# The small powers of the S5 weights, the samples' decayed keys and the stores at the mixer's end take other places in the order

## What was changed

- The S5 powers on VectorE become a generator in two parts. The first (two exponentials and the angle) runs ahead of the wait for the tokens' squares, the second where the whole was.
- In the input projection's odd blocks VectorE does the attention step of slot (n, 2) ahead of emptying the sample rows' product, not behind it.
- The samples' decayed keys (eight products of 64 x 512) move from GpSimd to VectorE, behind the sample tile's masked scores. The samples' queries are spread there too, and the block form of the retention queries moves from the head of tile 1 to that of tile 2.
- The samples' new states are stored from ScalarE's queue in two halves, where one store on SyncE's queue stood ahead of the attention's way out.
- The root of the head norms is taken after the third pair's softmax, not after the fourth, with an Exp of one column behind it. The norm's products on VectorE come ahead of the last pair's placing.
- The mixer no longer waits for the turned attention outputs to land. TensorE waits for them in the output projection, ahead of the samples' rows.

```diff
@@ -173,6 +173,7 @@
             return ctx.enter_context(self.nc.semaphore(name))
 
         self.w5_raw = [sem(f"w5_raw{b}") for b in range(2)]
+        self.attended = sem("attended")
         self.w5_out = [sem("w5_" + n) for n in ("fs_out", "cs_out", "a8_out")]
         self.ring_ready = [[sem(f"ring_ready{li}{r}") for r in range(RING)] for li in range(2)]
 
@@ -408,6 +409,7 @@
         st("a2", "kf", -(2 * np.pi - 6.28125), "a1")
         V.tensor_scalar(v["a2"], v["a2"], 3.1415925, -3.1415925, ALU.min, ALU.max).then_inc(self.a_ok, 1)
         exp("mag", v["x"])
+        yield
         dve.wait_ge(self.e2, 2)
         do("cs", "sh", "sh", ALU.mult)
         own.do(V.tensor_scalar(v["cs"], v["cs"], -2.0, 1.0, ALU.mult, ALU.add))
@@ -866,6 +869,8 @@
                 dve.wait_ge(g_in, 16)
                 for c in range(KC // 2, KC):
                     V.tensor_scalar(k.xT[:, c, :], k.xT[:, c, :], gcol[:, c:c + 1], None, ALU.mult).then_inc(gained_v, 1)
+                small_state = weights.vector(dve)
+                next(small_state)
                 dve.wait_ge(squares, TILES)
                 own.do(V.tensor_scalar(ss[:], ss[:], 1.0 / D, EPS, ALU.mult, ALU.add))
                 V.reciprocal(ms[:], ss[:]).then_inc(inverted, 1)
@@ -873,7 +878,7 @@
                 own.do(V.tensor_copy(rstd[64:128, 2:3], rstd[0:64, 2:3]))
                 for t in range(TILES):
                     dve.wait_ge(h_in[t], 16)
-                weights.vector(dve)
+                next(small_state)
                 dve.wait_ge(tables, 48)
                 for n in range(BLOCKS):
                     turned = n in ROTATED
@@ -891,6 +896,7 @@
                                         ).then_inc(copied[1], 1)
                     step((n, 1))
                     if n % 2:
+                        step((n, 2))
                         dve.wait_ge(done[2], n // 2 + 1)
                         for half in range(2):
                             m, rows = n - 1 + half, slice(64 * half, 64 * half + 64)
@@ -900,7 +906,6 @@
                             else:
                                 V.tensor_scalar(z[0:NS, 2, m * NB:(m + 1) * NB], zs[rows, 0:NB], rstd[rows, 2:3], None, ALU.mult
                                                 ).then_inc(copied[2], 1)
-                        step((n, 2))
 
 
 def mixer_tables(k, ctx):
@@ -962,6 +967,7 @@
         sq = z[:, 0, KA:QR].rearrange("p (h e) -> p h e", e=DV)
         so = sb("so", [P, PAIRS, HD])
         sml = sb("sml", [P, 3, PAIRS])
+        ahead = sb("ahead", [P, 1])
         msk = tmp[:, 0:512].rearrange("p (a b) -> p a b", a=2)
 
         pt = k.ps(ctx, "mix_pt", [P, 2, 512])
@@ -973,7 +979,7 @@
             "pages states own x_back "
             "blank decayed_s ss_new "
             "att decayed ocross orr kd state st_copied st_final st_stored kvm qm "
-            "qb s_scores s_scaled s_probs ps_turned ps_copied s_pv s_out s_stored s_loaded "
+            "qb s_scores s_scaled s_probs ps_turned ps_copied s_pv s_out s_stored "
             "s_masked o_ready squares osq root osil gated squared zeroed ss_stored actown").split()}
         kv_ready = [k.sem(f"mx_kv_ready{m}") for m in range(PAIRS)]
         flat_state = "h d e -> (h d) e"
@@ -995,7 +1001,7 @@
                         n = 2 * m + j
                         sp.dma_start(mix[DSEQ * n:DSEQ * (n + 1), 2, 0:512].rearrange("t (h e) -> t h e", h=H),
                                      k.d["smix"][m, NS * j:NS * (j + 1)].rearrange("(h t) e -> t h e", t=DSEQ)
-                                     ).then_inc(S["s_loaded"], 16)
+                                     ).then_inc(k.attended, 16)
 
                 for m in PAIR_ORDER:
                     if m == 2:
@@ -1012,13 +1018,8 @@
                 sp.wait_ge(S["s_pv"], 2)
                 sp.dma_start(k.h[:, 0:2, :], k.i["x_prompt"].rearrange("b (t p) d -> p (b t) d", p=P)).then_inc(S["x_back"], 16)
                 sp.dma_start(k.h[0:NS, 2, :], k.i["x_sample"].rearrange("b t d -> (b t) d")).then_inc(S["x_back"], 16)
-                sp.wait_ge(S["ss_new"], NSEQ)
-                sp.dma_start(k.o["ret_sample"][0].rearrange("n h d e -> n (h d) e")
-                             .rearrange("n (c p) e -> p n c e", p=P), ss[:]).then_inc(S["ss_stored"], 16)
                 for i, m in enumerate(PAIR_ORDER):
                     attention_leaves(i, m)
-                sp.wait_ge(S["s_loaded"], 32 * PAIRS)
-                sp.wait_ge(S["ss_stored"], 16)
                 sp.wait_ge(S["x_back"], 32)
 
             @block.gpsimd
@@ -1031,11 +1032,6 @@
                                             dk[:].unsqueeze(2).broadcast_to([P, H, DK]), ALU.mult).then_inc(S["kd"], 1)
                 nc.gpsimd.memset(qb[:], 0.0).then_inc(S["zeroed"], 1)
                 nc.gpsimd.memset(big[:], 0.0).then_inc(S["zeroed"], 1)
-                for n in range(NSEQ):
-                    nc.gpsimd.tensor_tensor(km[:, n * 512:(n + 1) * 512].rearrange("p (h d) -> p h d", h=H),
-                                            z[0:NS, 2, KR:VR].rearrange("p (h d) -> p h d", h=H),
-                                            dk_s[:, n].unsqueeze(2).broadcast_to([NS, H, DK]), ALU.mult).then_inc(S["kvm"], 1)
-
                 for t in range(TILES):
                     r = ROWS[t]
                     pool.wait_ge(S["osil"], t + 1)
@@ -1199,6 +1195,12 @@
                     own.do(nc.scalar.copy(prst[0:NS, i % 2, 2, :], pd[0:NS, i % 2, 2 * P:3 * P]))
                     act.sem_inc(S["ps_copied"], 1)
 
+                def ss_leaves(half):
+                    n = slice(NSEQ // 2 * half, NSEQ // 2 * (half + 1))
+                    act.wait_ge(S["ss_new"], NSEQ // 2 * (half + 1))
+                    act.dma_start(k.o["ret_sample"][0].rearrange("n h d e -> n (h d) e")
+                                  .rearrange("n (c p) e -> p n c e", p=P)[:, n], ss[:, n]).then_inc(S["ss_stored"], 16)
+
                 squares(0)
                 act.wait_ge(S["squared"], 1)
                 squares(1)
@@ -1216,9 +1218,14 @@
                 for i in range(1, PAIRS):
                     probs(i)
                     probs_copy(i)
-                act.wait_ge(S["osq"], 1)
-                nc.scalar.activation(nrm2[:], nrm[:], ACT.Sqrt).then_inc(S["root"], 1)
+                    if i < 3:
+                        ss_leaves(i - 1)
+                    if i == 2:
+                        act.wait_ge(S["osq"], 1)
+                        nc.scalar.activation(nrm2[:], nrm[:], ACT.Sqrt).then_inc(S["root"], 1)
+                        nc.scalar.activation(ahead[:], heads[:, 0:1], ACT.Exp)
                 act.wait_ge(S["st_stored"], 16)
+                act.wait_ge(S["ss_stored"], 32)
 
             @block.vector
             def _(dve):
@@ -1229,7 +1236,6 @@
                 dve.wait_ge(tables_ready, 16 * 8)
 
                 def sample_queries():
-                    dve.wait_ge(S["zeroed"], 2)
                     for b in range(2):
                         own.inc(V.tensor_copy(qb[64 * b:64 * b + 64].rearrange("p n (c x) -> p n c x", x=80)
                                               [:, :, :, b * DSEQ:(b + 1) * DSEQ],
@@ -1237,9 +1243,15 @@
                     own.sync()
                     dve.sem_inc(S["qb"], 1)
 
+                def sample_keys():
+                    for n in range(NSEQ):
+                        V.tensor_tensor(km[:, n * 512:(n + 1) * 512].rearrange("p (h d) -> p h d", h=H),
+                                        z[0:NS, 2, KR:VR].rearrange("p (h d) -> p h d", h=H),
+                                        dk_s[:, n].unsqueeze(2).broadcast_to([NS, H, DK]), ALU.mult).then_inc(S["kvm"], 1)
+
                 for t in range(TILES):
-                    if t == 1:
-                        sample_queries()
+                    if t == 2:
+                        dve.wait_ge(S["zeroed"], 2)
                         own.do(V.tensor_copy(big[:].rearrange("p (n x) -> p n x", x=264)[:, :, 0:256]
                                              .rearrange("p n (c y) -> p n c y", y=64)[:, :, :, 0:DSEQ],
                                              qt[:, 8:12, 256:320].rearrange("p c (n t) -> p n c t", t=DSEQ)))
@@ -1267,6 +1279,9 @@
                         dve.wait_ge(S["o_ready"], 1)
                         V.tensor_copy(o_dst, o_ps).then_inc(S["orr"], 1)
                     else:
+                        if t == 2:
+                            sample_queries()
+                            sample_keys()
                         dve.wait_ge(S["ocross"], t)
 
                         lots = [(pd[0:r], slice(0, 4))] if t == 1 else [(pd[NS * q:NS * q + NS, :, 0:2 * DV], slice(q, 4, 2))
@@ -1317,13 +1332,12 @@
                     add_state(n)
                 place(0)
                 softmax_in(2)
-                place(1)
                 dve.wait_ge(S["squared"], TILES)
                 own.do(V.tensor_scalar(nrm2[:], nrm2[:], 1.0 / DV, EPS, ALU.mult, ALU.add))
```

(15 more changed lines are left out.)

## What the kernel has to compute

```python
def _retention(q, k, v, s0):          # samples: n = 8 sequences, c = t = 8 tokens, 8 heads
    ...
    def step(s, chunk):
        qc, kc, vc = chunk
        att = jnp.einsum('nihd,njhd->nhij', qc, kc) * dmat[None]
        o = (jnp.einsum('nhij,njhe->nihe', att, vc)
             + jnp.einsum('nihd,nhde->nihe', qc * dq[None, :, :, None], s))
        s = s * dc[None, :, None, None] + jnp.einsum('njhd,njhe->nhde', kc * dk[None, :, :, None], vc)
        return s, o

def _even_mixer(xn, start, past_k, past_v, s0, w_in, w_out):
    z = xn @ w_in
    ...
    o_a = _moba_attention(q_a, k_all, v_all, start)
    o_r, s_new = _retention(q_r, k_r, v_r, s0.astype(jnp.float32))
    o_r = o_r * lax.rsqrt(jnp.mean(o_r * o_r, axis=-1, keepdims=True) + EPS)
    o_r = o_r.reshape(n, t, R_V) * jax.nn.silu(g_r.astype(jnp.float32))
    mixed = jnp.concatenate([o_a.reshape(n, t, A_W), o_r], axis=-1).astype(xn.dtype)
    return mixed @ w_out, k_a, v_a, s_new

def _s5_mixer(...):
    dt = jnp.exp(log_dt.astype(f32))[:, None]
    mag = jnp.exp(lr * dt)
    ang = li * dt
    ab_re = mag * jnp.cos(ang)
    ab_im = mag * jnp.sin(ang)
    ...
```

## Where the time went without the edit

| | |
|---|---|
| time, median of 3 runs | 1471.03 us (1469.1 to 1472.31) |
| the profiled execution's own time | 1468.94 us |
| its span, first to last instruction | 1466.8 us |
| PE (TensorE matmul) busy | 1169.9 us, 80% |
| DVE (VectorE) busy | 485.6 us, 33% |
| ACT (ScalarE) busy | 250.3 us, 17% |
| POOL (GpSimd) busy | 186.0 us, 13% |
| DMA moved | 482.83 MB, mean 329 GB/s |
| mixer stage, 206 to 269 us | DMA 230 GB/s |
| output projection and routing, 269 to 330 us | DMA 315 GB/s |
| layer 0's experts, 450 to 760 us | DMA 426 GB/s |

### Profiler output for the unedited kernel

The page is one execution under the profiler, slowest core; times in us unless marked ns, Lnnn a source line. Parts: engine busy times, 40 slices in busy tenths (PEclk is TensorE's granted clock), DMA queues, the critical chain, the costliest instruction groups (busy, mean ns, idle before and its releaser), DMA issues. The chain is left out here.

```text
span 1466.8 us, 26297 instructions
## 1 busy us (share of the span) xinstructions
PE 1169.9 (80%) x11355; PEld 666.4 (45%) x11355; DVE 485.6 (33%) x1300; ACT 250.3 (17%) x564; POOL 186.0 (13%) x162
## 2 busy tenths in 40 slices
PE   7799987698988676877776796998988775887664
PEld 4455566344554343443433666444555442543422
DVE  3434335024243222132123384254333312223123
ACT  2010124122111010110102263132110110110102
POOL 0699962000000000000001101000000000000000
PEclk9999999898999987998977797998997997997987
DMA  7345548677999999999997305927999999999994
GB/s 264 125 144 192 205 148 277 211 328 315 427 427 426 428 426 425 426 427 427 426 428 299 131 3 215 345 114 284 426 426 427 427 428 424 426 426 426 428 427 183
DMA packets 72173, 482.83 MB, mean 329 GB/s; under 512 B 16226, under 2 KB 34274, under 8 KB 46450
## 3 DMA queue, kind: packets, MB, share of 16 engines
q1 hardware_dynamic: 68034, 468.34, 77.8%
q0 software_dynamic: 2976, 11.08, 2.0%
q10 hardware_dynamic: 1040, 1.64, 0.3%
HBM read 466.65 MB, written 14.39 MB: 328 GB/s over the span
## 5 line engine op out<-in xcount | busy, mean ns | idle before, releaser
L1872 PE MATMUL gu<-arena,xgT_e 128*32 128x256 f32 x4096 | 281.3, 427 | 113.8 <-DMA arena<-in_moe_w 97.8
L1872 PEld LDWEIGHTS gu<-arena,xgT_e 128*32 128x32 f32 x4096 | 142.6, 121 | 240.0 <-issue 91.4
L1888 PE MATMUL yps<-arena,hidT_e 128*32 128x256 f32 x2048 | 151.4, 446 | 42.5 <-DVE hidT_e L2314 34.9
L726 PE MATMUL z_ps<-win_ring,xT 128*128 128x384 f32 x384 | 134.1, 507 | 16.7 <-DMA win_ring<-in_w_in_even 8.9
L2306 DVE TENSOR_TENSOR hid_e<-gu,act_g_e 64x256 f32<-64x256 f32 x64 | 38.3, 599 | 303.9 <-ACT act_g_e L2107 302.4
L1888 PEld LDWEIGHTS yps<-arena,hidT_e 128*32 128x32 f32 x2048 | 69.9, 123 | 93.4 <-DVE hidT_e L2314 49.6
L726 PEld LDWEIGHTS z_ps<-win_ring,xT 128*128 128x128 f32 x384 | 74.8, 199 | 68.3 <-DMA win_ring<-in_w_in_even 9.3
L2107 ACT ACTIVATE act_g_e<-gu 64x256 f32<-64x256 f32 x64 | 24.1, 376 | 341.1 <-PE gu L1872 341.1
L2318 DVE COPY token_rows<-yps 32x256 f32<-32x256 f32 x64 | 26.6, 415 | 164.3 <-PE yps L1888 164.3
L2115 ACT COPY token_rows<-yps 32x256 f32<-32x256 f32 x64 | 23.4, 365 | 316.9 <-PE yps L1888 316.9
L1880 PE MATMUL hps<-ident,hid_e 32*64 32x32 f32 x1024 | 44.3, 227 | 41.5 <-DVE hid_e L2306 41.4
(11 more groups left out here) (441 smaller groups left out, 1326.1 us busy)
## 6 DMA issues: line engine op xcount, KB each, us to landing
arena<-in_moe_w SPq DMA_DIRECT2D x192, 2048.0 KB, 36.7
win_ring<-in_w_in_even SPq DMA_DIRECT2D x11, 1536.0 KB, 10.8
arena<-in_s_w_glu SPq DMA_DIRECT2D x4, 2048.0 KB, 10.6
arena<-in_w_out_even SPq DMA_DIRECT2D x4, 1536.0 KB, 12.0
scratch_s_cs<-w_cs POOLq DMA_DIRECT2D x8, 576.0 KB, 5.0
arena<-scratch_s_cs SPq DMA_DIRECT2D x1, 4608.0 KB, 15.1
scratch_s_fs<-token_rows POOLq DMA_DIRECT2D x8, 512.0 KB, 3.2
arena<-scratch_s_fs SPq DMA_DIRECT2D x1, 4096.0 KB, 37.0
```

The lines of the kernel that those rows point to most:

```text
L726: last = nc.tensor.matmul(zp[:, t, n % 2, 0:NB], k.xT[:, c, P * t:P * (t + 1)], wr[:, r, c, :], start=c == 0, stop=c == KC - 1)
L1872: last = nc.tensor.matmul(out[STRIP[q], 0:WIDE], x[:, c, :], units[half][:, at:at + WIDE], start=c == 0, stop=c == KC - 1)
L1888: last = nc.tensor.matmul(yps[STRIP[q], 0:WIDE], hidT[:, j, :], w2[:, at:at + WIDE], start=j == 0, stop=j == 3)
```

## Timing with the edit

Run time went down by 0.7%.

The changed kernel takes 1461.36 us (median of 6 executions, 1452.95 to 1464.56) against 1470.19 us (1469.1 to 1472.31): a ratio of 0.993 with a 95% interval of 0.991 to 0.9951. It is faster, by 8.8 us where about 22 were forecast, and it lies above the forecast's range (1438 to 1460 us). The executions of the changed kernel lie wider apart than those of before: two near 1453.5 us, four from 1461 to 1465. The recorded one (1452.95 us, span 1451.1 us) is one of the two.

The account below looks back on a forecast made before the run. It took the TensorE-bound input projection and the mixer's chain of short steps to matter, with an earlier mixer end reaching the kernel's end whole; 10 + 4.5 + 9 = 23.5 us gave 1447.5, predicted as 1448 us, range 1438 to 1460.

Parts of the forecast that it names:

- The gap in the input projection closes, about 10 us: Input projection: with the S5 powers started earlier, TensorE's 7.81 us idle gap closes; with the probabilities' wait, about 10 us gained.
- a wait of 2.2 to 2.7 us for the probabilities: Input projection: the 2.66 us before the turned probabilities go, with the scores ahead of the sample rows.
- the GpSimd wait: Input projection: GpSimd waits for the powers and moves along with them, so its later 3.6 us gap stays.
- The retention's last sum comes 4.5 us earlier: Mixer's retention: tile 1 ends about 5 us earlier, and the last sum, at 230.66 us, comes about 4.5 us earlier.
- About 9 us less at the end: Mixer's end: only one store and two load issues, about 3 us, follow the last placing: about 9 us less.
- The sum is 10 + 4.5 + 9 us: Whole kernel: savings of input projection, retention and mixer's end add to 23.5 us, giving 1447.5 us.
- strongest way to the slow side: Keys outlast products, late powers' input delays the norm, states' halves delay small transfers, denser TensorE gets less clock: about 1475 us.

Follow-up runs that it names:

- projection's part alone: The kernel before with the S5 powers' first part ahead of the squares and the attention step ahead of emptying the sample rows: 1459.96 us, ratio 0.9914.
- mixer's part alone: The changed kernel with the input projection put back as before: 1471.1 us, ratio 0.9998.

## Review

### Why the prediction was right or wrong

The forecast was 1448 us, about 22 us less than before and the sum of three savings, 10 + 4.5 + 9 us; measured were 1461.36 us, 8.8 less. The main cause: only the input projection's part of the change brings time. In the mixer, 7.3 us saved at its end are lost again because TensorE's granted clock stays at half (0.50, 1.2 GHz) for more than 20 us, under the products for the samples' new states and the samples' attention. With the projection's part alone the kernel took 1459.96 us against the 1471.14 of the kernel before; with the mixer's part alone 1471.1 us, a ratio of 0.9998. The changed kernel was recorded twice, once in a faster execution (1452.95 us, the first record) and once in a slower one (1463.24 us, the second), and eight of its ten executions took as long as the slower. Each recorded mixer, with the clock from 24 to 44 us after its start, and the parts of its length (the last placing is VectorE's last step of the samples' attention):

| kernel | mixer starts | to the end of the last placing | from there to the next stage | mixer | clock | time, median |
|---|---|---|---|---|---|---|
| before | 206.34 | 50.5 | 12.2 | 62.7 | 1.00 | 1470.19 |
| changed, first record (1452.95 us) | 196.26 | 50.9 | 6.4 | 57.2 | 0.93 | 1461.36 |
| changed, second record (1463.24 us) | 196.47 | 58.8 | 5.0 | 63.7 | 0.50 | 1462.01 |
| projection's part alone | 196.35 | 52.2 | 10.8 | 63.0 | 1.00 | 1459.96 |
| mixer's part alone | 204.63 | 59.1 | 5.1 | 64.2 | 0.50 | 1471.1 |
| changed, states not stored | 196.90 | 59.8 | 3.6 | 63.3 | 0.50 | 1461.56 |
| changed, wait filled with products | 197.04 | 51.6 | 7.4 | 59.0 | 1.00 | 1453.01 |
| changed, keys on GpSimd | 196.33 | 48.6 | 6.2 | 54.8 | 1.00 | 1453.7 |

(All in us but the clock, which is a share of full speed. The last two have 1467.9 us of before beside them, the four above them 1471.14.)

- **"The gap in the input projection closes, about 10 us": right.** The powers began at 11.55 us, as their input had landed, TensorE's 7.81 us gap went, and the mixer started 10.1 us earlier. The parts of it were less right: a wait of 2.2 to 2.7 us for the probabilities stayed, and the GpSimd wait grew from 3.6 to 5.0 us. That leaves 6.8 of the 10.1 us. The other 3.3 fit the clock, which the forecast did not have: TensorE was granted 1.00 up to 55 us (0.93 before, up to 60 us) and 1.00 from 100 to 150 us (0.97 before, from 110 to 160 us). No run takes the two apart.
- **"The retention's last sum comes 4.5 us earlier": the size was off, and it was not passed on.** It came 3.0 us earlier, as the eight keys took 7.06 us on VectorE and not 5.3. Behind it TensorE waited 4 us for the second pair's pages. In five records, one of them with the keys on GpSimd, its scores could start only about 22 to 23 us after the mixer's start, when these pages had landed, and I had read no landing time. Even in the faster record, with the clock mostly full, the last placing ended 50.9 us after the mixer's start, no earlier than before (50.5).
- **"About 9 us less at the end": right in what it took away, off in size.** From the last placing to the next stage it took 5.0 to 6.4 us in place of 12.2, where 3 us were forecast. The term left out that the first small store stood behind the load of 1.25 MB of tokens on its own queue, and that from its return three more round trips of about 2.2 us follow one another. With the states' store left out the first return was still issued 6.4 us after its store.
- **"The sum is 10 + 4.5 + 9 us": this step failed, as it added the mixer's savings at an unchanged clock.** In the slower record the last placing ended 58.8 us after the mixer's start and not 50.5: 8.3 us lost, against 7.3 us gained behind it. Together with 10 us from the projection that makes 9, near the measured 8.8 and 9.1 us. Of the 14.5 us missing from the sum of 23.5, about 8 are the half clock (58.8 us against 50.9 in the faster record), 5 the retention's gain that never reached the last placing, and under 2 the end. The match is rougher than it looks: behind the mixer the slower record lost 3.3 us more before the experts' first products, so that its span is only 5.4 us shorter than that of before. A denser TensorE with less clock stood in the forecast's strongest way to the slow side; it came true in another form, a thinner TensorE.
- **What brings the half clock.** In the two records of the changed mixer TensorE was busy 3.27 and 4.06 of the 8 us that begin 16 us after its start, where the clock falls (6.87 before the change, 7.79 with the keys on GpSimd). With that stretch filled by 18 useless products (7.70 of 8 us busy) the clock stayed at 1.00 and the kernel took 1453.01 us, 14.9 less than before in place of 9: shown, by one record and four executions of at most 1454.04 us. With the keys on GpSimd that stretch is filled by products that VectorE's slower copies had delayed, and 1453.7 us followed, so the move of the keys to VectorE is the part of the change that costs time: 14.2 us gained without it, 9 with it (ratios 0.9874 to 0.9921 and 0.9909 to 0.9955, so the intervals still touch). That its cost is the clock and not the keys' own 7 us is argued from two rows, the start of the products for the new states: 219.5 us without the move, 219.9 with it.
- **The fall by itself is not the loss; its length is.** Before the change, and with the keys on GpSimd, TensorE has an idle stretch earlier in the mixer and the clock falls behind it as well (0.63 in the 4 us that begin 12 us after the mixer's start, and with the keys on GpSimd 0.64 in those that begin 12 us after it). There it is back at 1.00 ahead of the products for the new states.
- The page "TensorE: Matmul & The Clock Gate" of the Trainium skill, section "What's actually happening", says that the gate goes by how busy TensorE has been recently, and that the same kernel may differ from run to run. By that rule the trace agrees: the clock fell after the thin stretch, and the ten executions of the changed kernel lay at two levels (two near 1453.5 us, eight from 1460 to 1465). Where the page has a busy TensorE go back to the full clock, the slower record differs: it stood at 0.50 for 20 us while busy in all of them.
- **What stays open:** what decides whether the clock comes back soon after the thin stretch. In the faster record it was at 1.00 again some 28 us after the mixer's start, although TensorE had been less busy ahead of it (3.27 us) than in the slower (4.06 us). Open too is whether the keys on VectorE with a filled wait that fits would beat the keys on GpSimd; the filler overran its wait by about 4 us. And some us of a mixer's length do not show in the time: with the keys on GpSimd the recorded mixer is 4.2 us shorter than with the filled wait, and the kernels took the same (1453.7 and 1453.01 us).

### What to carry to other kernels

When work ahead of a transfer is made faster, look up when the transfer lands: TensorE may only stand still sooner, and here the chain behind then ran at half clock and paid 8 us, more than the 7.3 us saved at the mixer's end. Compare the granted clock of the stretch that sets the end, in more than one recorded execution when the times spread; a single good record (57.2 us of mixer) hid what most executions did (63.7 us). A wait of TensorE ahead of a chain that it bounds can be worth filling: the 18 useless products brought about 6 us. A small store that others wait for is better not put behind a large load on its queue: here it came back after 6.4 us with the load of 1.25 MB ahead of it, and after 1.5 us with nothing.

### What was not expected of the hardware

- 18 useless products, which outlast the wait they fill by about 4 us, made the kernel about 6 us faster than without them, each set against the kernel before as measured beside it (14.9 us gained and 9.1).
- TensorE was granted 0.50 for 20 us while busy for 20.00 of 20.00 us, in three of the recorded mixers.
- VectorE's copies beside GpSimd took many times as long: 2.60 us and 0.28 us for the same 128 x 256 copy, 4.90 and 0.60 us for the two of 64 x 256. A product of two SBUF tiles took 3.09 us beside GpSimd's keys and 0.68 us without. The page "GPSIMD Engine Reference" of the Trainium skill, section "8. Key points", names such contention over the shared SBUF interfaces, for VectorE instructions in a two-port mode or with two SBUF inputs. The product's row agrees; which mode the copies ran in no trace shows.
- Here that slowness seems to have helped: the late products filled the wait for the pages, which was 0.21 us long and not 4.
